# A hybrid decoder layer on one core: both MLP products as Strassen's seven products of halves

### Which function is being tuned?

```python
def _rmsnorm(x, g):
    return x * lax.rsqrt(jnp.mean(x * x, axis=-1, keepdims=True) + EPS) * g
...
    x = x + _rmsnorm(mix, g_post_mix)        # mix: recurrent heads and sparse attention, times w_out
    f = jnp.square(jax.nn.relu(_rmsnorm(x, g_pre_ffn) @ w_ff1)) @ w_ff2
    x = x + _rmsnorm(f, g_post_ffn)
```

### What does the change do?

Both products of the MLP are computed by Strassen's scheme: the output channels, the input channels and the tokens are each halved, and seven products of halves (M1 to M7) of sums and differences of the operands take the place of eight. Now all tokens are worked together and the weights are read as 64 pieces for the first product and 80 for the second, through six slots. GpSimd forms the sums of weights before ScalarE and VectorE split them; the sums of inputs and of hidden values are formed on GpSimd and VectorE. The first product runs 32 pairs of products (24 matmuls each; the hidden values are parked in SBUF in between) and then 16 groups of three products (M1, M7, M6; 36 matmuls each), for which two pieces and three sums of weights are needed. The second product runs five steps of 16 units; a unit is 24 matmuls in the first two steps and 12 in the last three, and takes one piece of 512 KB and one sum. The loops that were hardware loops (`Fori`) are unrolled.

```diff
...
+SLOTS_W = 6
+FIRST_PIECES = 4 * HT
+UNITS = 5 * HT
+PIECES = FIRST_PIECES + UNITS
+def used(n):
+    if n < 2 * HT:
+        return second_mm(n)
+    if n < FIRST_PIECES:
+        return last_mm(("M7", "M6")[n % 2], n // 2 - HT)
+    return unit_mm(n - FIRST_PIECES)
+def summed(n):
+    if n < 2 * HT:
+        return n + 1
+    return 2 * HT + 1 + (n // 2 - HT) if n < FIRST_PIECES else n - HT + 1
+def width(n):
+    if n < FIRST_PIECES:
+        return BLOCK if n >= 2 * HT and n % 2 else PIECE
+    return PIECE if n < FIRST_PIECES + 2 * HT else BLOCK
...
@@ -450,31 +542,39 @@
                     values(i * SLOTS + (SLOTS + j), j, v_mm, i * SLOTS + (j + 1))
-            def piece(s, n):
-                eng.dma_start(w_raw[s][:, :], w_mlp_d[bass.ds(n, 1), :, :].rearrange("a p c -> p (a c)")).then_inc(piece_in[s], 16)
+            def piece(n):
+                slot, landed = w_raw[n % SLOTS_W], piece_in[n % SLOTS_W]
+                if n < FIRST_PIECES:
+                    tile = (n + HT) % FT if n < 2 * HT else n // 2 - HT + n % 2 * HT
+                    eng.dma_start(slot[:, :], w1_d[tile]).then_inc(landed, 16)
+                    return
+                step, k = divmod(n - FIRST_PIECES, HT)
+                if step >= 3:
+                    eng.dma_start(slot[:, :], w2_d[k if step == 3 else HT + k]).then_inc(landed, 16)
+                    return
+                second = HT * P * D_MODEL
+                offset, apart = ((BLOCK, second), (0, second), (0, second + BLOCK))[step]
+                src = bass.AP(tensor=w2_d.tensor, offset=k * P * D_MODEL + offset, ap=[[D_MODEL, P], [apart, 2], [1, BLOCK]])
+                eng.dma_start(slot[:, :].rearrange("p (b c) -> p b c", b=2), src).then_inc(landed, 16)
             eng.wait_ge(pa_m, ATT_UNITS)
-            piece(0, 0)
+            piece(0)
             eng.wait_ge(gemm_mm, E_WO + 13)
...
+            piece(1)
+            piece(2)
             eng.wait_ge(gemm_mm, E_WO + 16)
...
+            def sum_weights(n):
+                r = w_raw[n % SLOTS_W]
+                a, b = r[:, 0:BLOCK], r[:, BLOCK:PIECE]
+                eng.wait_ge(piece_in[n % SLOTS_W], 16 * (n // SLOTS_W + 1))
+                if n < HT:
+                    ins = nc.gpsimd.tensor_tensor(a, a, b, ALU.add)
+                elif n < 2 * HT:
+                    ins = nc.gpsimd.tensor_tensor(b, b, a, ALU.add)
+                elif n < FIRST_PIECES:
+                    r = w_raw[(n + 1) % SLOTS_W]
+                    c, d = r[:, 0:BLOCK], r[:, BLOCK:PIECE]
+                    eng.wait_ge(piece_in[(n + 1) % SLOTS_W], 16 * ((n + 1) // SLOTS_W + 1))
+                    nc.gpsimd.tensor_tensor(c, c, a, ALU.subtract)
+                    nc.gpsimd.tensor_tensor(b, b, d, ALU.subtract)
+                    ins = nc.gpsimd.tensor_tensor(a, a, d, ALU.add)
+                else:
+                    step = (n - FIRST_PIECES) // HT
+                    if step == 1:
+                        ins = nc.gpsimd.tensor_tensor(b, b, a, ALU.add)
+                    elif step == 3:
+                        ins = nc.gpsimd.tensor_tensor(a, b, a, ALU.subtract)
+                    else:
+                        ins = nc.gpsimd.tensor_tensor(a, a, b, ALU.subtract if step == 4 else ALU.add)
+                ins.then_inc(w_sum_rd, 1)
...
+            def only_m4(j):
+                eng.wait_ge(mlp_ev, j + 1)
+                nc.gpsimd.tensor_tensor(h11[:, j, :], h11[:, j, :], h22[:, j, :], ALU.subtract).then_inc(d_rd, 1)
+            def difference_of_hidden(k):
+                g = 2 * k + 1
+                eng.wait_ge(h_rd, 2 * HT + 2 * k + 2)
+                eng.wait_ge(prod_mm, unit_mm(unit_of(g - 8)) if g >= 8 else second_mm(2 * HT - 1))
+                nc.gpsimd.tensor_tensor(sqT[:, g % 8, half_cols[1]], h21[:, k, :], h11[:, k, :], ALU.subtract).then_inc(hs_rd, 1)
+            def sum_for_m7(k):
+                nc.gpsimd.tensor_tensor(h21[:, k, :], h21[:, k, :], h22[:, k, :], ALU.add)
+            def sum_for_m1(k):
+                eng.wait_ge(hn_lo_rd, OPERANDS + 2 * k + 1)
+                nc.gpsimd.tensor_tensor(h11[:, k, :], h11[:, k, :], h22[:, k, :], ALU.add).then_inc(hs_rd, 1)
...
+            for n in range(AHEAD):
+                sum_weights(n)
+            for u in range(2 * HT):
+                n = u + AHEAD
+                if n < 2 * HT or n % 2 == 0:
+                    sum_weights(n)
+                if HT + 1 <= u < HT + 7:
+                    sum_input(2 * (u - HT - 1))
+                    sum_input(2 * (u - HT - 1) + 1)
+                if u < HT:
+                    only_m4(u)
+            for n in range(2 * HT + AHEAD + 1, FIRST_PIECES, 2):
+                sum_weights(n)
+            for k in range(AHEAD):
+                sum_weights(FIRST_PIECES + k)
+                difference_of_hidden(k)
+            for it in range(UNITS):
+                n = FIRST_PIECES + it + AHEAD
+                if n < PIECES:
+                    sum_weights(n)
+                if it + AHEAD < HT:
+                    difference_of_hidden(it + AHEAD)
+                if it < HT:
+                    sum_for_m7(it)
...
             def round_piece(n):
-                eng.wait_ge(piece_in[n % 4], 16 * (n // 4 + 1))
-                if n >= 4:
-                    eng.wait_ge(piece_mm, n - 3)
-                nc.scalar.copy(w_hi[n % 4][:, :], w_raw[n % 4][:, :]).then_inc(w_hi_rd, 1)
+                s, cols = n % SLOTS_W, slice(0, width(n))
+                eng.wait_ge(w_sum_rd, summed(n))
+                if n >= SLOTS_W:
+                    eng.wait_ge(prod_mm, used(n - SLOTS_W))
+                nc.scalar.copy(w_hi[s][:, cols], w_raw[s][:, cols]).then_inc(w_hi_rd, 1)
...
+            def hidden(i, src, dst):
+                nc.scalar.activation(relu_t[:, i % 2, :], src, ACT.Relu).then_inc(mlp_ev, 1)
+                eng.wait_ge(mlp_ev, i + 1)
+                nc.scalar.activation(dst, relu_t[:, i % 2, :], ACT.Square).then_inc(h_rd, 1)
+            def pair_hidden(u):
+                eng.wait_ge(park_rd, u + 1)
+                j = u % HT
+                hidden(u, (h11, h12)[u // HT][:, j, :], (h21, h12)[u // HT][:, j, :])
+            def last_hidden(i):
+                eng.wait_ge(park_rd, 2 * HT + i + 1)
+                h = (h11, h22)[i % 2][:, i // 2, :]
+                hidden(2 * HT + i, h, h)
+            def round_hidden(it):
+                k = it % HT
+                for i, g in enumerate(operands_of(it)):
+                    c = half_cols[1]
+                    if it < HT:
+                        src = (h11[:, k, :], sqT[:, g % 8, c])[i]
+                        eng.wait_ge(*((h_rd, 2 * HT + 2 * k + 1), (hs_rd, k + 1))[i])
+                    elif it < 2 * HT:
+                        src = (h12, h22)[i][:, k, :]
+                        eng.wait_ge(mid_rd, 2 * HT + k + 1)
+                    else:
+                        src = (h11, h12, h21)[it // HT - 2][:, k, :]
+                        eng.wait_ge(*((hs_rd, HT + k + 1), (mid_rd, 3 * HT + k + 1), (hs_rd, 2 * HT))[it // HT - 2])
+                    eng.wait_ge(prod_mm, unit_mm(unit_of(g - 8)) if g >= 8 else second_mm(2 * HT - 1))
+                    nc.scalar.copy(hn_hi[:, g % 8, c], src).then_inc(hn_hi_rd, 1)
...
             def rest_of_piece(n):
+                s, cols = n % SLOTS_W, slice(0, width(n))
                 eng.wait_ge(w_hi_rd, n + 1)
-                vec.tensor_tensor(w_lo[n % 4][:, :], w_raw[n % 4][:, :], w_hi[n % 4][:, :].bitcast(F32), ALU.subtract).then_inc(w_lo_rd, 1)
...
+            def pair_sums(u):
+                j = u % HT
+                x, y = (bank[b][:, 0:HALF] for b in pair_banks(u))
+                if u < HT:
+                    eng.wait_ge(pair_ev, u + 1)
+                    eng.wait_ge(prod_mm, second_mm(u))
+                    vec.tensor_tensor(h11[:, j, :], y, h22[:, j, :], ALU.add).then_inc(park_rd, 1)
+                    return
+                eng.wait_ge(prod_mm, first_mm(u))
+                eng.wait_ge(d_rd, j + 1)
+                vec.tensor_tensor(h22[:, j, :], x, h22[:, j, :], ALU.subtract).then_inc(mid_rd, 1)
+                eng.wait_ge(pair_ev, u + 1)
+                vec.tensor_tensor(h12[:, j, :], x, h12[:, j, :], ALU.add).then_inc(park_rd, 1)
+                vec.tensor_tensor(h11[:, j, :], h11[:, j, :], y, ALU.subtract).then_inc(m5_rd, 1)
+            def add_m1(j):
+                src = bank[last_bank("M1", j)][:, 0:HALF]
+                eng.wait_ge(prod_mm, last_mm("M1", j))
+                eng.wait_ge(m5_rd, j + 1)
+                vec.tensor_tensor(h11[:, j, :], h11[:, j, :], src, ALU.add)
+                vec.tensor_tensor(h22[:, j, :], h22[:, j, :], src, ALU.add).then_inc(mid_rd, 1)
+            def add_m7(j):
+                eng.wait_ge(prod_mm, last_mm("M7", j))
+                eng.wait_ge(mid_rd, HT + j + 1)
+                vec.tensor_tensor(h11[:, j, :], h11[:, j, :], bank[last_bank("M7", j)][:, 0:HALF], ALU.add).then_inc(park_rd, 1)
```

(242 more changed lines are left out.)

347 lines of the change are left out of this document (191 added, 156 removed).

### What does the profiler show before the change?

How to read it: one execution, slowest core, us unless ns; L and a number is a source line. 1 busy time by engine, 2 the same in 40 slices (tenths; PEclk the granted TensorE clock), 3 DMA queues, 4 the chain that set the end, 5 groups by cost and what they waited for, 6 DMA issues and landing times.

```text
span 814.0 us, 17256 instructions
## 1 busy us (share of the span) xinstructions
PE 772.5 (95%) x6315; PEld 654.1 (80%) x6315; DVE 513.2 (63%) x984; ACT 450.3 (55%) x902; POOL 100.9 (12%) x113
## 2 busy tenths in 40 slices
PE   5997999999999998999999999999999999999994
PEld 4862577745776653469999999999999999999993
DVE  4638999999574436864878785444447755544444
ACT  4546555511386565766568787443347777633440
POOL 0797353300000001000000000000000100000000
PEclk9998999999999999999999999999999999999997
DMA  8454429999829999643135555555555655555451
GB/s 314 153 167 151 145 105 336 390 394 382 289 65 360 308 339 387 226 163 133 46 115 178 170 170 176 182 169 171 177 173 185 213 180 170 172 176 181 162 174 55
DMA packets 69792, 166.90 MB, mean 205 GB/s; under 512 B 8995, under 2 KB 14628, under 8 KB 69348
## 3 DMA queue, kind: packets, MB, share of 16 engines
q1 hardware_dynamic: 64484, 145.54, 52.6%
q10 hardware_dynamic: 2592, 10.59, 3.7%
q0 software_dynamic: 2656, 9.98, 3.3%
HBM read 161.40 MB, written 4.67 MB: 204 GB/s over the span
## 4 chain that ended last, share of the span: by engine, by line
PE 84%; DVE 5%; ACT 4%; DMA 3%; issue 3%; SPq 1%; DVEq 0%; ACTq 0%
PE bank L1950 48%; PE bank L1517 9%; PE bank L1757 5%; PE bank L1931 5%; PE bank L1627 3%; PE bank L1733 3%; PE bank L1662 3%; DMA regX<-in_cv 1%; DMA regQ<-in_ck 1%; PE bank L1855 1%; PE bank L1867 1%; DVE scp L1100 1%; PE bank L1600 1%; PE bank L1641 1%; PE bank L1880 1%
## 5 line engine op out<-in xcount | busy, mean ns | idle before, releaser
L1367 DVE TENSOR_TENSOR w_lo<-w_raw,w_hi 128x1024 fp32r<-128x1024 f32 x128 | 156.8, 1225 | 120.4 <-ACT w_hi L927 119.8
L927 ACT CAST w_hi<-w_raw 128x1024 fp32r<-128x1024 f32 x128 | 134.1, 1048 | 88.6 <-DMA w_raw<-in_w_mlp 88.6
L1950 PE MATMUL bank<-hn_hi,w_hi 128*128 128x272 f32 x512 | 148.0, 289 | 0.9 <-ACT regQ L909 0.9
L1950 PE MATMUL bank<-h_lo,w_hi 128*128 128x272 f32 x512 | 148.5, 290 | 0.0
L1950 PE MATMUL bank<-hn_hi,w_lo 128*128 128x272 f32 x512 | 148.1, 289 | 0.0
L1950 PE MATMUL bank<-h_hi,w_hi 128*128 128x272 f32 x512 | 147.7, 289 | 0.0
L1950 PE MATMUL bank<-h_hi,w_lo 128*128 128x272 f32 x512 | 147.6, 288 | 0.0
L1950 PE MATMUL bank<-hn_lo,w_hi 128*128 128x272 f32 x512 | 147.1, 287 | 0.0
L1950 PEld LDWEIGHTS bank<-hn_hi,w_hi 128*128 128x128 f32 x512 | 96.3, 188 | 1.2 <-ACT regQ L909 1.1
L1950 PEld LDWEIGHTS bank<-hn_lo,w_hi 128*128 128x128 f32 x512 | 96.4, 188 | 0.1
L1950 PEld LDWEIGHTS bank<-h_hi,w_hi 128*128 128x128 f32 x512 | 96.5, 188 | 0.0
(11 more groups left out here) (288 smaller groups left out, 1386.3 us busy)
## 6 DMA issues: line engine op xcount, KB each, us to landing
w_raw<-in_w_mlp SPq DMA_DIRECT2D x128, 512.0 KB, 3.4
arena<-in_ck SPq DMA_DIRECT2D x96, 256.0 KB, 5.3
arena<-in_cv SPq DMA_DIRECT2D x96, 256.0 KB, 4.4
regQ<-in_ck SPq DMA_DIRECT2D x32, 256.0 KB
regX<-in_cv SPq DMA_DIRECT2D x32, 256.0 KB, 4.1
wring<-in_w_in ACTq DMA_DIRECT2D x12, 512.0 KB, 5.9
wring<-in_w_in SPq DMA_DIRECT2D x8, 512.0 KB, 8.4
regX<-in_xT SPq DMA_DIRECT2D x4, 544.0 KB, 5.7
```

The costliest lines, as they stand in the source:

```text
L927: nc.scalar.copy(w_hi[n % 4][:, :], w_raw[n % 4][:, :]).then_inc(w_hi_rd, 1)
L1367: vec.tensor_tensor(w_lo[n % 4][:, :], w_raw[n % 4][:, :], w_hi[n % 4][:, :].bitcast(F32), ALU.subtract).then_inc(w_lo_rd, 1)
L1950: ins = pe.matmul(out, lhs[s][:, k * P:(k + 1) * P], rhs(k), start=(first and k == 0 and i == 0), stop=(last and k == KT - 1 and i == 2))
```

### What were the times without the change?

| | before |
|---|---|
| time, median of 3 runs | 813.46 us (812.8 to 814.72) |
| the profiled execution: span (its own time is this span, the first to the last instruction) | 814.0 us |
| busy: TensorE (PE) / VectorE (DVE) / ScalarE (ACT) / GpSimd (POOL) | 772.5 / 513.2 / 450.3 / 100.9 us |
| chain that ended last: share of the MLP's matmuls (L1950) | 48% |
| mean granted TensorE clock | 0.988 |
| first matmul of the MLP; last one | 413.0 us; 801.4 us |

### What happened to the run time?

The edit cost 16.4% of the run time.

The changed kernel takes 949.04 us (946.35 to 953.38) against 814.09 us beside it: a ratio of 1.164, 95% interval 1.161 to 1.168. It is 135 us slower.

A forecast was written before the change was run, and what follows sets the result against it. TensorE was taken to bound the stretch that changes. From 813.5 us, 48.4 us saved and 5 + 3 + 3 us added (slot waits, last three steps, start and end) gave 776 us, range 765 to 800 us.

The forecast's parts named there:

- What bounds the stretch, and what is saved: From 420.5 to 801 us TensorE is never idle; 384 of the MLP's 3072 matmuls go, at 126 ns each saving 48.4 us.
- What is added has to hide: In the MLP, ScalarE and VectorE splits of 1.05 and 1.23 us (1024 columns), 0.44 us (272) hide beside TensorE.
- The second part of that step: ScalarE's and VectorE's work fits under 3.0 us per pair of products, except about six pairs where VectorE needs some 3.5 us.
- The way to "slower" that was named: GpSimd's sums beside busy VectorE take 1.6 times as long, adding about 24, 19 and 24 us: near 835 us; slower 0.08.
- Waiting for slots in the groups of three: Last 16 groups of the first product: a slot's way takes 9.5 us against 9.1 us for six slots; about 5 us waiting.
- The last three steps: Second product: units of 1.51 us want 512 KB, 347 GB/s; DMA has moved 394 GB/s, GpSimd's 1.26 us fits; 3 us counted.
- Start and end: A longer preparation of the first inputs and the last sums behind the end cost 1.5 us each.

### Why was the prediction wrong?

**What bounds the stretch, and what is saved: right.** TensorE bounded the kernel before from 420 to 801 us, and 384 matmuls fewer are worth 48 us. With both causes named below taken away, the two stages that TensorE fills (the second 16 pairs, the second step of the second product) take 48.9 and 48.1 us for 384 matmuls, 127 and 125 ns each.

**The step that failed: "What is added has to hide. By the rows, ScalarE and VectorE need 1.05 and 1.23 us to split 1024 columns and 0.44 us for 272".** The durations were taken from a stretch in which GpSimd stood still, and used for one in which it works. The main cause of the 135 us is a block between GpSimd's sums and those VectorE instructions that read two operands from SBUF: where the two meet, one waits for the other's whole instruction. With the sums replaced by fills that read no SBUF, and nothing else changed, the time fell from 949 to 861 us, and VectorE's 1024 columns from 1637 to 1225 ns in the mean. The fills are a little shorter than the sums by themselves, which can account for at most 30 of these 88 us. The block costs time in every stage. In the second step of the second product it is all that slows TensorE: 65.8 us with it, 48.1 us without, 48.4 us wanted. The Trainium skill states it, on "SBUF — State Buffer", section "Who interferes with whom": a VectorE instruction with two SBUF inputs contends with a GpSimd instruction that reads SBUF, and not with one that only writes it. The traces agree: 1024 columns took 2.26 us against a sum and 1.22 us alone, and 1225 ns in the mean beside fills.

A row could have warned of it. In the trace of the kernel before, ahead of the stretch that was read for the forecast, VectorE multiplies 128 x 544 values eight times, both operands in SBUF. The median is 718 ns and the longest 3612 ns (minimum, median and maximum in the first line), and the long one runs beside two sums of GpSimd: it ends at 32.22 us, 0.59 us after the second sum.

```profile
L1051 DVE TENSOR_TENSOR regR<-regM,regQ x8: 709/718/3612, 24.1 to 28.6; 128x544 f32<-128x544 f32 x8
28.61 3.61 DVE L1051 TENSOR_TENSOR regR<-regM,regQ 128x544 f32<-128x544 f32 x1
28.98 1.35 POOL L515 TENSOR_TENSOR lx<-lx,regQ 128x544 f32<-128x544 f32 x1
30.28 1.35 POOL L516 TENSOR_TENSOR lx<-lx,regQ 128x544 f32<-128x544 f32 x1
```

**The second part of that step: engine times summed, the order of waits not followed.** For a pair of products I compared each engine's sum with TensorE's 3.0 us. But ScalarE's hidden value waits for VectorE's sum, VectorE's next subtraction for ScalarE's rounding behind that hidden value, and VectorE's next sum stands behind the subtraction. This ring of waits takes 4.69 us a pair with the block, and 3.82 us without it and without other work between (from one subtraction of VectorE to the next in the kernel with fills, 533.64 and 537.46 us): over 3.0 either way. With ScalarE's rounding put ahead of the waiting hidden values, and nothing else changed, the time fell from 949 to 910 us; together with the fills it fell to 803 us. The block is thus worth 88 us with the ring in place and 108 us without it (910 to 803), the fills' shorter work included, the ring 39 us with the block in place and 58 us without it. The parts do not add up simply; that part of the block hides in the time for which VectorE waits in the ring is likely, but was not shown.

**The way to "slower" that was named: right engine pair, the lesser victim.** It had GpSimd's sums stretched 1.6 times beside a busy VectorE, for about 835 us. The sums were stretched less (in the groups of three from 3.8 to 4.9 us for three, in the last three steps from 1.26 to 1.50 us), and VectorE's 272 columns about twofold and its 1024 columns by a third in the mean. It was VectorE for which TensorE waited most: 54.9 us for the split of weights in the first product, 36.5 us for that of hidden values in the second. The chance of 0.08 for slower rested on a stretch in which GpSimd was busy for 0.00 and 4.37 us; the row above lies outside it.

**Waiting for slots in the groups of three: about right in size.** 5 us were forecast; with the sums replaced by fills and ScalarE's order changed, 7 us are left (79.6 against 72.6), and 4 us more on the way into the second product.

**The last three steps: mis-sized.** 3 us were forecast from bandwidth (347 GB/s wanted, 394 seen). With block and ring both taken away these steps still take 13 us too long (86.0 against 72.6), at 230 to 301 GB/s, with TensorE waiting at the end of a row of waits that begins with a landing. The peak rate of a slice was no evidence that each piece goes through landing, sum and split inside the 9.1 us of six slots. A piece landed 4.9 us after its issue here, where 3.4 us was the median before; with the fill, the split and the product that is 8.9 us, and the handing on from the split to the product (0.5 us or more) is already too much.

**Start and end.** 1.5 us each were forecast. In the changed kernel the first matmul of the MLP came at 416.2 us instead of 413.0, and from the start of the last one to the end it is 19.3 us against 12.9 us before: 3.2 and 6.4 us.

With block and ring gone the kernel's span was 801.0 us, 35 us over the 765.6 us of 814.0 - 48.4: about 13 in the last three steps, 11 in the groups and on the way into the second product, 6 at the end and 5 in the first 16 pairs. The last of these was not followed up. Taking both away thus gave back 148 of the 183 us between 765.6 us and the changed kernel's 949.0 us.

### What carries over to other kernels?

Before work is moved to an idle GpSimd, look at what VectorE does in the same stretch: where VectorE reads two operands from SBUF and GpSimd reads SBUF too, their times have to be added, not laid side by side (here a split of 1.22 us took up to 2.35 us). Look through the whole trace for a place where the two already meet: the longest of a group against its median shows it. Where two in-order engines hand values to each other in both directions, walk once round the ring of their program orders: if each waits for the other within one iteration, the sum of the ring is the period, however late the data is wanted (here 4.69 us a pair against TensorE's 3.0). An engine's total against the bottleneck's total shows neither.

### What did the runs show of the hardware?

The block is exact enough to read by eye: of the 79 recorded subtractions of 1024 columns in the MLP of the changed kernel, the 16 that met no GpSimd sum (one by 0.03 us) took 1.21 to 1.23 us, and the 63 that met one took 1.74 us in the mean and up to 2.35 us. Additions with one operand in PSUM took 0.42 to 0.44 us in both cases. In the kernel with fills (0.53 us for 512 columns) the 70 subtractions of 1024 columns that met one took 1.22 to 1.23 us, as alone.

The granted clock fell too: in the changed kernel it was 0.86 from 421 to 507 us, where TensorE stood still between pairs, and 1.00 in the same pairs when block and ring were gone. After an idle time of 2.47 us and 1.1 us of matmuls at 0.126 us, the matmuls from 417.3 to 420.4 us followed each other at 0.227 us, at a granted clock of 0.50, the lower of the two levels (1.2 against 2.4 GHz). This makes a stall dearer than its length. Of the 2688 matmuls of the MLP 389 followed at about 0.225 us in the changed kernel, none before: at 0.1 us each they are worth at most 39 us, an estimate from above, since some of it passes in waits.
